# Weight stream of a two-layer decoder trunk: one load of 1 MB for two neighbouring weight groups instead of one load of 512 KB for each

### Which function is being tuned?

```python
for l in range(DEPTH):                       # DEPTH = 2, SEQ = 256, D_MODEL = 2048
    y = mixer_sublayer(x, w_in[l], lbs[l], a_norm_w[l], c_sinks[l], w_out[l], cos, sin)
    x = layer_norm(ALPHA * x + y, ln1_g[l], ln1_b[l])
    y = conv_ffn(x, w_gate[l], w_up[l], conv_w[l], conv_b[l], w_down[l])
    x = layer_norm(ALPHA * x + y, ln2_g[l], ln2_b[l])

def mixer_sublayer(...):
    proj = x @ w_in
    ...
    oA, oB, oC = hgrn2(...), dilated_attention(...), banded_attention(...)
    return jnp.concatenate([oA, merge(oB), merge(oC)], axis=-1) @ w_out

def conv_ffn(x, w_gate, w_up, conv_w, conv_b, w_down):      # D_FF = 5632
    g, u = x @ w_gate, x @ w_up
    gc = conv_b + (causal convolution of g with three taps per column)
    return (jax.nn.silu(gc) * u) @ w_down
```

### Which lines change?

The first eight groups of the first layer are loaded as before. From the ninth on, nothing is issued for a group in an odd slot; for a group in an even slot one transfer brings this group and the next into two neighbouring slots. It is issued once the later of the two slots is free, that is when TensorE is done with group n - 5 instead of n - 6. ScalarE waits for both groups on the semaphore of the even slot, which rises when the whole 1 MB has landed. Sizes, order and count of all computing instructions stay the same.

```diff
@@ -351,11 +351,17 @@ def load(w, layer, moving, n, row, col)
                 s = (moving + n) % RING
 
-                wait_groups(sp, layer, moving + n + 1 - RING)
                 if row == 0:
                     sp.sem_inc(first_rows, 1)
-                src = w[bass.ds(layer, 1), row * P:(row + GK) * P, bass.ds(col, CW)]
-                sp.dma_start(raw[:, s, :, :], src.rearrange("l (k p) n -> p (l k) n", p=P)).then_inc(raw_in[s], 16)
+                if layer == 0 and moving + n < GC:
+                    wait_groups(sp, layer, moving + n + 1 - RING)
+                    src = w[bass.ds(layer, 1), row * P:(row + GK) * P, bass.ds(col, CW)]
+                    sp.dma_start(raw[:, s, :, :], src.rearrange("l (k p) n -> p (l k) n", p=P)).then_inc(raw_in[s], 16)
+                elif s % 2 == 0:
+                    wait_groups(sp, layer, moving + n + 2 - RING)
+                    src = w[bass.ds(layer, 1), row * P:(row + 2 * GK) * P, bass.ds(col, CW)]
+                    sp.dma_start(raw[:, s:s + 2, :, :].rearrange("p s k n -> p (s k) n"),
+                                 src.rearrange("l (k p) n -> p (l k) n", p=P)).then_inc(raw_in[s], 16)
 
@@ -534,7 +540,10 @@ def split_hi(layer, moving, n)
                 s = (moving + n) % RING
 
-                act.wait_ge(raw_in[s], layer * (LAYER_FILLS * 16) + ((moving + n) // RING + 1) * 16)
+                if layer == 0 and moving + n < GC:
+                    act.wait_ge(raw_in[s], ((moving + n) // RING + 1) * 16)
+                else:
+                    act.wait_ge(raw_in[s - s % 2], layer * (LAYER_FILLS * 16) + ((moving + n) // RING + 1) * 16)
                 wait_groups(act, layer, moving + (n + 1 - RING))
                 act.activation(whi[:, s, :, :], raw[:, s, :, :], ACT.Copy).then_inc(hi_done, 1)
```

### What does the profiler show before the change?

One profiled execution on the slowest core, in us unless ns is written; L12 is line 12 of the kernel. 1 busy time (PEld: TensorE's weight loads), 2 busy tenths in 40 slices (PEclk: granted clock), 3 DMA queues, 4 the chain that ended last, 5 costly groups with the idle time before them and its releaser, 6 DMA issues.

```text
span 2230.4 us, 28289 instructions
## 1 busy us (share of the span) xinstructions
PE 2210.9 (99%) x11376; PEld 1890.4 (85%) x11376; DVE 1400.5 (63%) x1744; ACT 1035.4 (46%) x1287; POOL 234.1 (10%) x246
## 2 busy tenths in 40 slices
PE   9999999999999999999999999999999999999998
PEld 7888887888888888888888888888888888888886
DVE  5655676776666666554485556667766666655445
ACT  5444555444444444433464445554444444444332
POOL 1651000120000000000008410001100000000000
PEclk9999999999999999999999999999999999999999
DMA  8555565666666666666665554756666666666664
GB/s 295 174 163 160 160 210 170 187 191 190 190 190 191 190 189 207 212 195 192 187 192 169 162 162 150 225 171 188 190 190 189 190 189 189 189 230 195 193 194 151
DMA packets 214802, 420.92 MB, mean 189 GB/s; under 512 B 13040, under 2 KB 15120, under 8 KB 213648
## 3 DMA queue, kind: packets, MB, share of 16 engines
q1 hardware_dynamic: 211968, 406.64, 59.2%
q0 software_dynamic: 2432, 12.22, 1.5%
q10 hardware_dynamic: 272, 0.26, 0.0%
HBM read 416.97 MB, written 2.10 MB: 188 GB/s over the span
## 4 chain that ended last, share of the span: by engine, by line
PE 97%; DVE 1%; DMA 1%; ACT 0%; issue 0%; DVEq 0%; ACTq 0%
PE ps L1131 29%; PE ps L1066 16%; PE ps L1068 16%; PE ps L1067 16%; PE ps L1135 15%; PE ps L1093 1%; PE ps L1228 1%; PE ps L1202 1%; PE ps L1179 1%; DMA raw<-in_w_down_dram 1%; PE ps L1235 0%; DVE xres L833 0%; PE ps L1248 0%; PE ps L1249 0%; PE ps L1247 0%; DMA raw<-in_w_gate_dram 0%
## 5 line engine op out<-in xcount | busy, mean ns | idle before, releaser
L756 DVE TENSOR_TENSOR wlo<-raw,whi 128x1024 fp32r<-128x1024 f32 x767 | 968.5, 1269 | 706.8 <-ACT whi L539 703.4
L539 ACT ACTIVATE whi<-raw 128x1024 fp32r<-128x1024 f32 x767 | 806.9, 1058 | 853.6 <-DMA raw<-in_w_down_dram 284.9
L1131 PE MATMUL ps<-xT,whi 128*128 128x512 f32 x2816 | 657.2, 390 | 1.4 <-DVE xT L773 0.8
L1131 PEld LDWEIGHTS ps<-xT,whi 128*128 128x128 f32 x2816 | 522.3, 188 | 107.7 <-ACT qkT L558 2.1
L1066 PE MATMUL ps<-whi,xT 128*128 128x512 f32 x928 | 371.9, 401 | 0.3 <-DVE xT L773 0.3
L1068 PE MATMUL ps<-whi,xT 128*128 128x512 f32 x928 | 362.2, 390 | 0.0
L1067 PE MATMUL ps<-wlo,xT 128*128 128x512 f32 x928 | 361.3, 389 | 0.0
L1135 PEld LDWEIGHTS ps<-xT,wlo 128*128 128x128 f32 x2816 | 350.0, 192 | 7.2
L1135 PE MATMUL ps<-xT,wlo 128*128 128x256 f32 x2816 | 352.2, 283 | 0.0
L1066 PE MATMUL ps<-whi,hT 128*128 128x512 f32 x704 | 274.1, 389 | 0.3 <-DVE wlo L756 0.3
L1067 PE MATMUL ps<-wlo,hT 128*128 128x512 f32 x704 | 273.9, 389 | 0.0
(11 more groups left out here) (168 smaller groups left out, 1148.8 us busy)
## 6 DMA issues: line engine op xcount, KB each, us to landing
raw<-in_w_gate_dram SPq DMA_DIRECT2D x176, 512.0 KB, 4.0
raw<-in_w_up_dram SPq DMA_DIRECT2D x176, 512.0 KB, 3.9
raw<-in_w_down_dram SPq DMA_DIRECT2D x176, 512.0 KB, 3.9
raw<-in_w_in_dram SPq DMA_DIRECT2D x175, 512.0 KB, 3.6
raw<-in_w_out_dram SPq DMA_DIRECT2D x64, 512.0 KB, 4.3
xres<-in_x_dram POOLq DMA_DIRECT2D x4, 512.0 KB, 8.1
lnb<-in_ln_g_dram POOLq DMA_DIRECT2D x2, 1024.0 KB, 7.4
lnb<-in_ln_b_dram POOLq DMA_DIRECT2D x2, 1024.0 KB, 10.3
```

The costliest lines, as they stand in the source:

```text
L539: act.activation(whi[:, s, :, :], raw[:, s, :, :], ACT.Copy).then_inc(hi_done, 1)
L756: dve.tensor_tensor(wlo[:, s, :, :], raw[:, s, :, :], whi[:, s, :, :].bitcast(F32), ALU.subtract)\
L1131: ins = pe.matmul(ps[:, bank, :], whi[:, s, kk, cols], xT[:, kt, :, :].rearrange("p a s -> p (a s)"), start=kt == 0, stop=kt == KT - 1)
```

### What were the times without the change?

| | |
|---|---|
| median of 3 runs | 2231.49 us (2231.3 to 2231.86) |
| the profiled execution, its own time | 2232.26 us |
| its span in the trace | 2230.4 us |
| TensorE matmuls busy | 2210.9 us, 99% of the span |
| VectorE busy | 1400.5 us, 63% |
| ScalarE busy | 1035.4 us, 46% |
| queue of the weight loads | 406.64 MB, 59.2% of the 16 DMA engines' span |
| chain that ended last | PE 97%, DVE 1%, DMA 1% |

### Faster or slower?

The kernel now needs 1.6% more time.

The changed kernel takes 2267.34 us (median of 4 runs, 2264.5 to 2269.9) against 2231.51 us for the kernel before (4 runs): 35.8 us more, a ratio of 1.0162 with a 95% interval of 1.0149 to 1.0174. The span of its profiled execution is 2265.7 us.

The account below looks back on a forecast made before the run. The prediction took TensorE to bound the kernel; 17 us at three stage ends plus a few microseconds for late pairs made about 19 us, so 2250.5 us, with a range of 2243 to 2263.

Parts of the forecast that it names:

- Bound by TensorE, nothing to win: Whole kernel: TensorE's matmuls are busy for 2210.9 of 2230.4 us, so fewer, larger loads win nothing; chance of faster 0.02.
- The stage ends: Three stage ends with a following group: norm's second half 5.2 us later, TensorE idle, 3 x 5.7 = 17 us.
- The steady stream: Pairs between the stage ends: some 3 us of slack, so no loss except a few microseconds for late pairs.
- The strongest way to the other side: At the stage ends: norm's work fits between second pass and first transposes, time stays at 2231.5 us; chance of same 0.05.

### Why the time came out at 2267 us, and what the prediction missed

**The main cause.** A split is the pass of ScalarE, then of VectorE, that turns a loaded weight group into its high part and its low part (`wlo`) for TensorE. The pairing costs 35.8 us (2231.5 to 2267.3 us) because a split now starts later for two reasons: the load is issued one group later, and the even group of a pair must wait until the odd one has landed too. The later issue alone, with loads of 512 KB, costs 15.0 us (2245.6 against 2230.6 us). Adding only the wait for both landings takes the loss to 42.5 us (2274.6 against 2232.0 us); the two transfers of 512 KB do somewhat worse there than the one of 1 MB in the changed kernel, where 35.8 - 15.0 = 20.8 us are left for that wait. This 20.8 is a remainder: the wait without the later issue was not run. The DMA engines aren't too slow on the whole (the weight queue took 59.2% of their time before and 55.2% after), but where other loads fill them for a few microseconds the shorter lead shows.

**Bound by TensorE, nothing to win: right.** The prediction said that fewer, larger loads can't shorten a kernel whose matmuls are busy for 99% of the span. TensorE gained 1 us at the very start and nothing lasting anywhere else. The Trainium skill, page "DMA: Bandwidth & Descriptors", section "Measured (HBM→SBUF, 128 partitions, SWDGE, issued from GpSimd)", advises to batch transfers to 1 MiB or more for 75% or more of the peak rate. The loads here are issued from SyncE. For a load by itself the traces agree (1 MB in 5.1 us, 512 KB in 3.7 us). Two loads of 512 KB issued one behind the other brought their 1 MB in 5.2 us too, so the larger transfer gained next to nothing here, and each group waits for its neighbour's bytes.

**The stage ends: right in mechanism and size.** At the end of such a stage the last five groups are taken twice, for one half of the tokens and then for the other, and only the second pass frees their slots. The prediction had the load of the first group of the next stage wait for that second pass, its data 5.1 us later, the norm of the first 128 tokens stuck behind its split for about 9 us, and TensorE idle for 5.7 us at each of three ends, 17 us in all. Measured in the changed kernel: 5.2 us to landing; the second half of the norm 5.0 us later (5.2 forecast); matmuls that fell behind those of the kernel before by another 6.2, 6.3 and 5.5 us at the three ends, 17.9 us in all. About 1 us of this is a lowered clock of TensorE, for which the prediction had no term. With these three pairs alone in the kernel before, the norm came 8.6 us later and the kernel took 19.5 us more. With the norm put ahead of that split, and all loads as in the change, 11.1 of the 35.8 us came back (10.3 if each kernel is compared with the kernel before on its own chip), so about half of the stage ends' loss is order alone.

**The steady stream: here it failed.** The prediction gave every pair about 3 us of slack and took it for enough nearly everywhere; for pairs that come late all the same it allowed 2 us in its sum. They cost 17.9 us. This is read from how far each matmul of the changed kernel starts behind the same matmul of the kernel before: 3.0 us of that delay arise at the start of the stream, 6.8 beside the loads of the norms' gains and offsets, 3.9 in the first pass over the last five groups of a stage (the skewed ends) and 4.2 in the gated part. The term is too small by 15.9 of the 16.8 us between the forecast of 2250.5 us and 2267.3 us. The slack was worked out for a quiet stretch, and these places are not quiet:

- *Beside other transfers.* Behind the loads of the second norm's gains and offsets a pair issued at 900.10 us had landed only at 910.6 us, 10.5 us later, so nothing of its 11 us was left. These two windows, of the kernel before and of the changed one, stand around the same spot of the program (PE, PEld, DVE, ACT, POOL busy, granted clock, DMA share, GB/s):

```profile
887.00:897.00 10.00, 10.00 (x45) 8.26 (x44) 1.23 (x1) 0.82 (x2) 0.00 (x0) 1.00 0.98 356
```

```profile
900.00:911.00 11.00, 10.95 (x49) 8.73 (x47) 2.36 (x2) 2.13 (x3) 0.00 (x0) 1.00 1.00 377
```

  The DMA engines are full in both. The kernel before had the same hole in its stream (ScalarE idle for 9.18 us ahead of its split at 896.94 us) and survived it with its lead of five groups, 13.6 us. In the changed kernel the four such places cost 6.8 us together; with those gains and offsets cut to a quarter of their bytes the kernel took 2260.4 us, 7 us less. At the start of the stream a pair issued at 24.3 us beside the loads of the residual stream landed 11.1 us later, which cost another 3.0 us; no run isolates this.
- *In the first pass of the skewed ends.* There TensorE works on one half of the tokens only and goes through a group in 1.36 us (six matmuls, 0.227 us apart) instead of 2.7. The pair of the last two groups was issued at 363.36 us, one whole group and three half ones ahead of its use: 2.7 + 3 x 1.36 = 6.8 us, where 5.1 + 1.1 + 1.2 = 7.4 us are needed. Four ends, 3.9 us; this was read from the timeline and not isolated by a run.
- *In the first chunks of the gated part*, 4.2 us. Here VectorE's work between the splits comes in long stretches and GpSimd works beside it; this was read from the timeline and not isolated by a run.
- The rest of the stream does hold the slack: from 600 to 855 us TensorE was busy for 255.00 of 255 us in both traces.

With the later issue given, nearly all of this hangs on the wait for both landings, as is shown by the run with the same late issue and single landings: there TensorE waited for a `wlo` once, for 0.6 us, where the changed kernel does so 17 times for 12.0 us.

**The strongest way to the other side** that the prediction named was that the norm's work might still fit between the second pass and the first transposes, at no cost. It didn't: it began 2 us after TensorE's second pass had ended.

### What carries over to other kernels?

Compute the slack of a prefetch where its consumers are fastest, its engine's program order has other work behind it, and the DMA engines are full with something else, not in the quiet stretch; a depth that looks generous there may be what carries the kernel over ten microseconds of full queues. Merging two loads takes lead from the first one twice, by its later issue and by its later landing, and the second can be the dearer. And where an engine that works in program order has a step with late data ahead of a step on the critical path, the order is the cheaper thing to mend: 11 of the 35.8 us came back here for one constant.

### What did the runs show of the hardware?

**Idle stretches lowered TensorE's clock; where it cost and where not.** Windows of the changed kernel at the first stage end, and at 914 us (PE, PEld, DVE, ACT, POOL busy, granted clock, DMA share, GB/s):

```profile
380.70:385.10 4.40, 0.00 (x0) 0.00 (x0) 3.08 (x8) 2.59 (x4) 0.00 (x0) 1.00 1.04 392
385.10:391.90 6.80, 5.91 (x28) 5.84 (x29) 4.83 (x12) 5.05 (x8) 0.00 (x0) 0.50 0.02 7
391.90:396.00 4.10, 3.77 (x22) 2.76 (x21) 4.03 (x7) 3.52 (x7) 0.00 (x0) 1.00 0.00 0
...
914.20:917.60 3.40, 3.40 (x10) 2.62 (x9) 2.37 (x3) 2.08 (x4) 0.00 (x0) 0.50 0.37 140
```

After 4.4 us without a matmul the granted clock went from 1.00 to 0.50 (2.4 to 1.2 GHz) for 6.8 us, at each of the three ends, and once more for 3.4 us at 914 us, behind the late pair for which TensorE had waited 2.1 us. In the kernel before it fell only at the very end. The matmuls in these stretches ran at half speed, but at the stage ends they are the transposes, which wait for the norm anyhow: during the first sixteen of them the delay grew by 1.6 us, and 1.3 us was given back in the wait for the norm's second half. What stayed of the slow stretch was about 0.5, 0.5 and 0.1 us at the three ends. At 914 us, where ordinary matmuls stood in it, it cost about 1.6 us, nearly as much as the wait for the late pair itself. The Trainium skill, page "TensorE: Matmul & The Clock Gate", section "HAM oscillation — how this bites in real kernels", describes how waits for DMA let the clock fall so that the next stretch of matmuls starts slow. The trace agrees at the stage ends, where the wait was for a norm held up by a late load; at 914 us the matmuls had resumed at the full clock and it fell 1.1 us later.

**Two loads of 512 KB issued one behind the other land as late as one of 1 MB.** With both landings awaited, a pair issued from 452.61 us on, its two loads 0.4 us apart, was split from 457.81 us on, 5.2 us later, as long as the single load of 1 MB took. The issue, the split and the weight queue of that kernel:

```profile
452.61 0.88 SPq L359 DMA_DIRECT2D raw<-in_w_up_dram  x2
...
457.81 2.01 ACT L542 ACTIVATE whi<-raw 128x1024 fp32r<-128x1024 f32 x2 [3.13 <-issue]
...
q1 hardware_dynamic: 211968, 406.64, 54.5%
```

**The DMA engines' share fell with the moment of issue, not with the size.** The weight queue took 59.2% of their time in the kernel before, 54.3% and 54.5% in the two kernels with 512 KB loads issued at the pairs' moments, and 55.2% with 1 MB loads.
